# Reordered loads, norms and TensorE queue in a hybrid decoder step

**Profiler page.** One profiled execution on the slowest core, in us unless ns is written; L12 is line 12 of the kernel. 1 busy time (PEld: TensorE's weight loads), 2 busy tenths in 40 slices (PEclk: granted clock), 3 DMA queues, 4 the chain that ended last, 5 costly groups with the idle time before them and its releaser, 6 DMA issues. The chain is left out here.

```text
span 2671.0 us, 42418 instructions
## 1 busy us (share of the span) xinstructions
PE 2304.8 (86%) x12990; PEld 1758.4 (66%) x12990; DVE 1246.3 (47%) x1978; ACT 780.9 (29%) x1376; POOL 694.6 (26%) x723
## 2 busy tenths in 40 slices
PE   8878887489998755998988999588999999999998
PEld 2434443355554333776667777466999999999998
DVE  0776767343332323666656667554211111135554
ACT  1111111033331003555545555321211111123332
POOL 1998998222210430212222121121000000000000
PEclk9988998599999787989979989799999999999999
DMA  7677677798892349436553553221211111122110
GB/s 243 182 238 235 210 236 226 167 137 111 109 116 65 72 133 230 128 111 162 143 123 101 146 152 107 69 92 57 87 47 47 47 45 46 47 73 69 52 56 27
DMA packets 266557, 316.95 MB, mean 119 GB/s; under 512 B 59450, under 2 KB 174564, under 8 KB 266044
## 3 DMA queue, kind: packets, MB, share of 16 engines
q1 hardware_dynamic: 205564, 243.57, 33.3%
q0 software_dynamic: 16768, 44.88, 9.6%
q10 hardware_dynamic: 44048, 26.35, 3.4%
HBM read 283.00 MB, written 36.44 MB: 120 GB/s over the span
## 5 line engine op out<-in xcount | busy, mean ns | idle before, releaser
L382 PE MATMUL pp<-w_in_sb,xT_sb 128*128 128x512 f32 (+3 forms) x864 | 362.7, 581 | 6.2 <-DMA w_in_sb<-in_w_in 6.2
L235 POOL TENSOR_TENSOR key_products<-key_pages,sb_q_rows 128x512 f32<-128x512 f32 x256 | 338.2, 1359 | 38.2 <-DMA key_pages<-in_cache_sb_kv 33.4
L1991 PE MATMUL pg<-h_turned_hi,w_gu_hi 128*128 128x344 f32 x1056 | 338.2, 320 | 10.1 <-DVE h_turned_lo L2039 10.1
L1993 PE MATMUL pg<-h_turned_hi,w_gu_lo 128*128 128x344 f32 x1056 | 338.1, 320 | 0.0
L1992 PE MATMUL pg<-h_turned_lo,w_gu_hi 128*128 128x344 f32 x1056 | 337.8, 320 | 0.0
L382 PEld LDWEIGHTS pp<-w_in_sb,xT_sb 128*128 128x128 f32 (+1 forms) x864 | 159.4, 187 | 200.5 <-issue 193.3
L647 PE MATMUL ph_c<-rows_turned,w_cmp 128*128 128x510 f32 (+1 forms) x576 | 253.1, 567 | 15.5 <-ACT rows_turned L671 12.1
L2034 DVE TENSOR_TENSOR w_gu_lo<-late,w_gu_hi 128x512 fp32r<-128x512 f32 x88 | 60.9, 692 | 402.1 <-ACT w_gu_hi L2004 402.1
L926 POOL TENSOR_SCALAR late<-late 128x128 f32<-128x128 f32 (+3 forms) x64 | 105.2, 1644 | 548.0 <-DVE late L1183 548.0
L2120 PE MATMUL py<-w_down_hi,act_hi 128*128 128x256 f32 x704 | 202.5, 288 | 16.7 <-DVE w_down_lo L2177 16.6
L2102 POOL DMA_DIRECT2D out_y_prompt<-y_rows x32 | 17.5, 545 | 743.1 <-DVE y_rows L2160 743.1
(11 more groups left out here) (282 smaller groups left out, 4258.0 us busy)
## 6 DMA issues: line engine op xcount, KB each, us to landing
key_pages<-in_cache_sb_kv SPq DMA_DIRECT2D x256, 256.0 KB, 3.1
late<-in_cache_sb_kv SPq DMA_DIRECT2D x256, 256.0 KB, 3.0
late<-in_w_gate_up SPq DMA_DIRECT2D x88, 256.0 KB, 2.9
late<-in_cache_nsa_kv SPq DMA_DIRECT2D x128, 128.0 KB, 5.9
late<-in_cache_nsa_kv POOLq DMA_DIRECT2D x128, 128.0 KB, 5.5
late<-in_w_down SPq DMA_DIRECT2D x4, 2816.0 KB, 10.8
w_in_sb<-in_w_in SPq DMA_DIRECT2D x5, 2048.0 KB, 17.7
scratch_T_hi<-turned_hi ACTq DMA_DIRECT2D x8, 896.0 KB
```

What stands on the lines that cost most here:

```text
L235: eng.tensor_tensor(prod[:, m % PR], kr[:, m % KR], qb[:, b % 2], ALU.mult).then_inc(multiplied, 1)
L382: mm = eng.matmul(pp[0:R, m % 4, 0:b - a], xT[:, u, k, 0:R], w[:, k, a:b], start=(k == 0), stop=(k == KT - 1))
L1991: eng.matmul(pg[:, e, c, 0:CW], w_hi[:, h, j, :], hT_hi[:, k, cols], start=k == 0, stop=False)
L1993: mm = eng.matmul(pg[:, e, c, 0:CW], w_lo[:, h, j, :], hT_hi[:, k, cols], start=False, stop=k == KT - 1)
```

**Timings so far.**

| | before |
|---|---|
| median of 3 runs | 2681.45 us (2676.24 to 2690.98) |
| profiled execution | 2672.62 us |
| its span | 2671.0 us |
| mean granted TensorE clock | 0.918 of full speed |
| busy: PE, DVE, ACT, POOL | 2304.8, 1246.3, 780.9, 694.6 us |
| 60 to 400 us (projection): busy PE, DVE, ACT, POOL of 340 us | 286.6, 243.8, 46.5, 308.7 us |
| prompt attention, first to last score matmul | 1014.5 to 1689.9 us |
| 1250 to 1400 us (attention): busy PE, DVE, ACT, POOL of 150 us | 131.0, 91.8, 75.1, 30.3 us |
| 1700 to 1900 us (output projection and its edges): busy PE of 200 us | 150.45 us |

**Reference program.**

```python
def project(xn, pos, w_in, g_q, g_k):
    p = xn @ w_in
    q = p[..., :OFF_KV].reshape(B, T, NSA_HEADS, HEAD_DIM)
    kv = p[..., OFF_KV:OFF_GATE].reshape(B, T, 3, 2, NSA_KV_HEADS, HEAD_DIM)
    gates = jax.nn.sigmoid(p[..., OFF_GATE:OFF_SB]).reshape(B, T, NSA_HEADS, 3)
    q = rope(rms_norm(q, g_q), pos)
    k = rope(rms_norm(kv[:, :, :, 0], g_k[:, None, :]), pos)
...
def sb_attend(q, q_pos, k, v, k_pos):
    z = jnp.einsum('bthd,bshd->bhts', q, k).astype(jnp.float32) * HEAD_DIM ** -0.5
    mask = k_pos[None, :] < q_pos[:, None]
    log_1m = jnp.where(mask, jax.nn.log_sigmoid(-z), 0.0)
    suffix = lax.cumsum(log_1m, axis=3, reverse=True) - log_1m
    a = jnp.where(mask, jnp.exp(jax.nn.log_sigmoid(z) + suffix), 0.0)
    return jnp.einsum('bhts,bshd->bthd', a.astype(v.dtype), v)

def finish(x, gates, o_cmp, o_slc, o_win, o_sb, g_on, g_os, w_out, g_ffn, w_gu, w_down):
    o_nsa = gates[..., 0:1] * o_cmp + gates[..., 1:2] * o_slc + gates[..., 2:3] * o_win
    mix = jnp.concatenate([rms_norm(o_nsa, g_on), rms_norm(o_sb, g_os)], axis=2).reshape(B, T, MIX_WIDTH)
    h = x + mix @ w_out
    gu = rms_norm(h, g_ffn) @ w_gu
    return h + (jax.nn.silu(gu[..., :D_FF]) * gu[..., D_FF:]) @ w_down
```

**Change tried.**

- Attention: in a slot TensorE multiplies the values of unit s-3 first, then the scores of unit s, then turns unit s-2. Before, the values came last.
- Attention, start: six transfers of the first stick-breaking head go out from the queues of SyncE and ScalarE, not from GpSimd's; two constants of the cached attention are loaded before the values of the other branches.
- Projection: the norms leave GpSimd. ScalarE takes the square root, VectorE the reciprocal; ScalarE waits in its queue for VectorE's sums. The sigmoid of the gates is taken once at the end.
- Output projection: the same for its norms; the loads, weight roundings and the second turning are in another order.

```diff
@@ -234,31 +232,8 @@
                         eng.wait_ge(reduced, m - PR + 1)
                     eng.tensor_tensor(prod[:, m % PR], kr[:, m % KR], qb[:, b % 2], ALU.mult).then_inc(multiplied, 1)
 
-                def row_norm(n):
-                    R, u = rows(n), n % 2
-                    eng.wait_ge(x_squared, n + 1)
-                    eng.tensor_scalar(ss[0:R, u, 1:2], ss[0:R, u, 0:1], 1.0 / D, EPS, ALU.mult, ALU.add)
-                    eng.drain()
-                    eng.tensor_tensor(ss[0:R, u, 1:2], ss[0:R, u, 1:2], half[0:R, 0:1], ALU.pow).then_inc(x_rstd, 1)
-
-                def head_norm(n):
-                    R, u = rows(n), n % 2
-                    eng.wait_ge(qk_summed, n + 1)
-                    eng.tensor_scalar(hss[0:R, u, 0:14], hss[0:R, u, 0:14], 1.0 / HD, EPS, ALU.mult, ALU.add)
-                    eng.drain()
-                    eng.tensor_tensor(hss[0:R, u, 0:14], hss[0:R, u, 0:14], half[0:R, 0:14], ALU.pow).then_inc(qk_rstd, 1)
-
-                row_norm(0)
-                for n in range(NTILE):
-                    if n + 1 < NTILE:
-                        row_norm(n + 1)
-                    for k in (0, 1, 2):
-                        for m in pages(n, k):
-                            multiply(m)
-                    for i, m in enumerate(pages(n, 3)):
-                        if i == 2:
-                            head_norm(n)
-                        multiply(m)
+                for m in range(NPG):
+                    multiply(m)
 
             @block.scalar
...
@@ -266,7 +241,13 @@
                     R, u = rows(n), n % 2
                     eng.wait_ge(x_loaded[u], 16 * (n // 2 + 1))
                     eng.drain()
-                    eng.activation(junk[0:R, :], x[0:R, u, :], ACT.Square, accum_out=ss[0:R, u, 0:1]).then_inc(x_squared, 1)
+                    eng.activation(junk[0:R, :], x[0:R, u, :], ACT.Square, accum_out=ss[0:R, u, 0:1])
+                    if n == 0:
+                        eng.wait_ge(eps_set, 1)
+                    if n >= 2:
+                        eng.wait_ge(x_rstd, n - 1)
+                    eng.drain()
+                    eng.activation(ss[0:R, u, 2:3], ss[0:R, u, 0:1], ACT.Sqrt, scale=1.0 / D, bias=eps[0:R, :]).then_inc(x_rooted, 1)
 
                 def store_rows(n):
                     R, u, t0 = rows(n), n % 2, (n - 1) * P
@@ -323,10 +304,15 @@
                     eng.activation(sq[0:R, 0:8, :].rearrange("p h d -> p (h d)"), pj[0:R, u, 0:512], ACT.Square)
                     kk = pj[0:R, u, 512:1280].rearrange("p (r c e) -> p r c e", r=3, c=2)[:, :, 0, :]
                     eng.activation(sq[0:R, 8:14, :].rearrange("p (r j) d -> p r (j d)", j=2), kk, ACT.Square).then_inc(qk_squared, 1)
-                    eng.activation(g["gates"][0:R, (n - 1) % NTILE, :], pj[0:R, u, GATE0:GATE0 + 24], ACT.Sigmoid)
+                    eng.activation(graw[0:R, (n - 1) % NTILE, :], pj[0:R, u, GATE0:GATE0 + 24], ACT.Copy)
+
+                    eng.wait_ge(qk_summed, n + 1)
+                    eng.activation(hss[0:R, u, 0:14], hss[0:R, u, 0:14], ACT.Sqrt, scale=1.0 / HD, bias=eps[0:R, :]).then_inc(qk_rooted, 1)
                     if n >= 1:
                         store_turned(n - 1)
                 store_rows(TILES)
+                eng.activation(g["gates"][:, 0:TILES, :], graw[:, 0:TILES, :], ACT.Sigmoid)
+                eng.activation(g["gates"][0:NB, TILES, :], graw[0:NB, TILES, :], ACT.Sigmoid)
                 store_turned(TILES)
 
...
@@ -399,6 +385,11 @@
                         eng.tensor_tensor(xT[:, u, 4 * b:4 * b + 4, 0:R], px[:, b, :].rearrange("p (k r) -> p k r", k=4)[:, :, 0:R],
                                           gat[:, 4 * b:4 * b + 4].to_broadcast([P, 4, R]), ALU.mult).then_inc(x_ready, 1)
 
+                def row_rstd(n):
+                    R, u = rows(n), n % 2
+                    eng.wait_ge(x_rooted, n + 1)
+                    eng.reciprocal(ss[0:R, u, 1:2], ss[0:R, u, 2:3]).then_inc(x_rstd, 1)
+
                 def rotate(n):
                     R, u = rows(n), n % 2
                     own = list(pages(n, 3))
@@ -406,7 +397,11 @@
                     eng.tensor_reduce(hss[0:R, u, 0:14], sq[0:R, :, :], AX.X, ALU.add).then_inc(qk_summed, 1)
                     for m in own[0:2]:
                         reduce(m)
-                    eng.wait_ge(qk_rstd, n + 1)
+                    eng.wait_ge(qk_rooted, n + 1)
+                    eng.reciprocal(hss[0:R, u, 0:14], hss[0:R, u, 0:14])
+                    if n + 1 < NTILE:
+                        row_rstd(n + 1)
+                    eng.drain()
                     rs = hss[0:R, u, 0:14].to_broadcast([R, 14, HD])
                     kk = pj[0:R, u, 512:1280].rearrange("p (r c j d) -> p r c j d", r=3, c=2, j=2)
                     eng.tensor_tensor(r1[0:R, 0:8, :], pj[0:R, u, 0:512].rearrange("p (h d) -> p h d", d=HD), rs[:, 0:8, :], ALU.mult)
@@ -449,8 +444,10 @@
                             ins = eng.scalar_tensor_tensor(ts_lo[:, out, :], src, s, ts_hi[:, out, :].bitcast(F32), ALU.mult, ALU.subtract)
                         ins.then_inc(turned_saved, 1)
 
+                eng.memset(eps[:, :], EPS).then_inc(eps_set, 1)
                 eng.wait_ge(gat_loaded, 16)
                 save_xT(0)
+                row_rstd(0)
                 for n in range(NTILE):
                     for k in (0, 1):
...
@@ -857,16 +855,19 @@
                     v = io["sb_p"].rearrange("(t p) (c h d) -> c p t h d", p=P, c=2, h=NH)[1][:, :, bass.ds(h, 1), :]
                     eng.dma_start(vs[:, u], v.rearrange("p t o d -> p t (o d)")).then_inc(values_loaded[u], 16)
 
+                q_rows = io["T_hi"][T_QS * HD:T_QS * HD + HD, :]
+                for half in range(2):
+                    eng.dma_start(qs[HD * half:HD * half + HD, 0].bitcast(F32), q_rows).then_inc(first_loaded, 16)
                 eng.dma_start(masksf[:, :, :], io["c_masks"]).then_inc(masks_loaded, 16)
                 eng.dma_start(cmaskf[:, :, :], io["c_cmask"]).then_inc(masks_loaded, 16)
                 eng.dma_start(rowok[:, :], io["c_rowok"]).then_inc(masks_loaded, 16)
                 eng.dma_start(late[:, 8192:10240], g["z_s"]).then_inc(z_loaded, 16)
+                eng.dma_start(tri[:, :], io["c_tri"]).then_inc(dec_loaded, 16)
+                eng.dma_start(diag[:, :], io["c_diag"].rearrange("a h d -> a (h d)")).then_inc(dec_loaded, 16)
+                load_values(0, 0)
                 for j in range(2):
                     eng.dma_start(vx[:, 0, :, j, 0:HD], io["nsa_p"].rearrange("(t p) e -> p t e", p=P)[:, :, 384 + j * HD:448 + j * HD]).then_inc(vx_loaded, 16)
                     eng.dma_start(vx[:, 1, :, j, 0:HD], io["win_p"].rearrange("(t p) e -> p t e", p=P)[:, :, 128 + j * HD:192 + j * HD]).then_inc(vx_loaded, 16)
-                load_values(0, 0)
-                eng.dma_start(tri[:, :], io["c_tri"]).then_inc(dec_loaded, 16)
-                eng.dma_start(diag[:, :], io["c_diag"].rearrange("a h d -> a (h d)")).then_inc(dec_loaded, 16)
                 load_values(1, 1)
                 eng.dma_start(io["win_p_out"], io["win_p"][SEQ - WINDOW:SEQ, :]).then_inc(row_stored, 16)
 
@@ -907,7 +908,7 @@
                                                  (qn_lo[0:HD], "T_lo", T_QN, nsa_loaded), (qn_lo[HD:P], "T_lo", T_QN, nsa_loaded))[parts]:
                         eng.dma_start(dst[:, u], heads[part][bass.ds(h + t, 1)].rearrange("o d t -> d (o t)")).then_inc(loaded[u], 16)
 
-                load_head(0, 0)
+                load_head(0, 0, slice(6, 10))
                 load_head(1, 1)
 
                 def body(N, kv):
@@ -933,7 +934,10 @@
                 def scores(N, kv, s):
                     u, t, kind, lo, tiles = FRONT[s]
                     if s % H == 0:
-                        eng.wait_ge(sb_loaded[u], N * 96 + 96)
+                        if zero(N) and u == 0:
+                            eng.wait_ge(first_loaded, 96)
+                        else:
+                            eng.wait_ge(sb_loaded[u], N * 96 + 96 * u)
                     if s % H == 1:
                         eng.wait_ge(nsa_loaded[u], N * 64 + 64)
                     if zero(N) and s == 2:
@@ -1037,12 +1041,12 @@
 
                 def body(N, kv):
                     for s in range(U):
+                        kvb = lambda m: kv if m >= 0 else (1 if isinstance(N, int) else 0)
+                        if not (zero(N) and s < 3):
+                            product(N, kvb(s - 3), s - 3)
                         scores(N, kv, s)
-                        kvb = lambda m: kv if m >= 0 else (1 if isinstance(N, int) else 0)
                         if not (zero(N) and s < 2):
                             transposes(N, s - 2)
-                        if not (zero(N) and s < 3):
-                            product(N, kvb(s - 3), s - 3)
                         sample(N * 2 + s // H, s % H)
 
                 def tail(s):
@@ -1075,6 +1079,8 @@
             @block.scalar
             def _(eng):
```

(94 more changed lines are left out.)

**Effect.** Run time went up by 9.9%.

| | before | after |
|---|---|---|
| median | 2686.22 us (2676.24 to 2695.50) | 2964.48 us (2929.01 to 2980.95) |
| ratio | 1 | 1.0993, 95% interval 1.0881 to 1.1104 |
| profiled execution, its span | 2672.62, 2671.0 us | 2980.95, 2979.3 us |
| prompt attention | 1014 to 1690: 676 us | 988 to 2010: 1022 us |
| TensorE there: busy, idle | 592.8, 83.2 us | 809.6, 212.4 us |

The kernel became 10% slower.

A forecast was written before the change was run, and what follows sets the result against it. The prediction took TensorE to pace attention: 2681 us, plus 155 for new stalls, minus 70 for loads and norms, gave 2766 us. It forecast 2765 us, 8 in 10 between 2665 and 2865, slower at 0.80.

The forecast's parts named there:

- The stall: Attention: value products right behind the transposes wait for evictions, 0.7 us for VectorE's, 1.5 for ScalarE's; 277 us gross, +155 net.
- the 120 us that were to be absorbed: Attention: already present idle time and the decode matmuls falling into the stall absorb some 120 of 277 us gross.
- Copies hidden by the decode matmuls: Attention: evictions mostly land during decode matmuls and existing idle time; loses only 20 us, kernel 2631 us; faster 0.14.
- Direct loads at the start of attention: Attention's start: direct loads of the first head take about 22 of the 28.3 us there.
- Norms off GpSimd: Projection: GpSimd loses its powers, 33 us gained; output stage: ScalarE's root and VectorE's reciprocal take about 15 of 27.6 us.

**Why the prediction had the direction and missed the size.**

The main cause of the 10% is the place of the value products: right behind the turning of the same unit, they wait for its copies out of PSUM (157 us for the copies, 36 us for the output copy, in waits of about 1 us), and those waits take TensorE's granted clock in attention from 0.90 to 0.69, which draws out its unchanged instructions from 593 to 810 us. With the old order put back alone the kernel took 2629 us instead of 2964.

- **The stall: right in mechanism, near in size, partly by luck.** The forecast was that TensorE would wait for the copies, longer for ScalarE's than for VectorE's, 277 us gross, and that attention would lose 155 us net. TensorE's idle time in attention grew by 129 us. In one wide slot the wait was 1.74 us where 1.5 had been read off the trace before; the 97 waits for ScalarE's copies averaged 1.2 us, the 49 for VectorE's 0.9. But 36 of the 193 us that the values waited are a wait that was not counted, and the 120 us that were to be absorbed cannot be read from a trace: it shows that 52 us of older waits ahead of the turning went, not how much the decode matmuls hid. With ScalarE's copy ahead of its exponential the waits for ScalarE fell from 115 to 43 us and the kernel to 2820 us, so the exponential was indeed most of what held that copy back. (The 690 us that the prediction gives for the 256 slots are 675 in the trace before, which changes nothing in its sum.)
- **The clock: the term that was missing, and the step that failed.** The sum counted only idle time and took TensorE's instructions at their old durations. They became 217 us longer, more than the whole net loss that was forecast for attention. At either level of the clock they are about as long as before, 0.13 us a record at the upper and 0.24 (0.23 before) at the lower; but 634 of the 1022 us lie at the lower level, against 135 of 676. With six matmuls added in each slot's wait, 213 us of extra work, attention fell from 1022 to 856 us and the clock rose to 0.96: the clock falls because TensorE has no work in those waits. The Trainium skill, "TensorE: Matmul & The Clock Gate", section "What's actually happening", says that "the default state is throttled, and activity releases the throttle"; these numbers agree. In its section "A second HAM failure mode: psum-queue depth-cycling" that page of the Trainium skill tells of a kernel in which short idle times between groups of matmuls make the clock swing; here it swung too, with 47 stretches at the lower level against 14 before, and 180 waits of 1.1 us on average.
- **Copies hidden by the decode matmuls: the strongest argument for faster, wrong.** It needed attention to lose no more than 20 us. The waits of the values alone came to 193 us.
- **A wait that was not foreseen.** VectorE copies the finished outputs of a query tile before the next tile's first product may overwrite them. With the products at the head of the slot TensorE waited 36 us for that. It did so too with the values of four slots ago, where the waits for evictions were down to 1.7 us and the kernel took 2636 us; so this wait alone costs little.
- **Direct loads at the start of attention: predicted 22 us, gained none.** Ahead of the first scores TensorE idled 28.3 us before and 29.2 us after. Before, the key came last; after, the mask constants, for which the first scores wait as well. The trace before already held the limit: VectorE had finished these constants at 1005.7 us and the scores started at 1014.5, so an earlier key could gain at most 8.8 us. After, not even that came: counted from the last matmul of the stage before, the constants' loads went out 2 us later, behind the new loads in SyncE's queue, and VectorE began on the constants 10 us later. Why they landed so much later no run shows. Then 12.3 us go by until the keys of the second branch land, where before 13.0 us were spent on a constant of the cached attention.
- **Norms off GpSimd: near in size.** The projection's last matmul came at 435.8 instead of 461.5 us, 26 us for the predicted 33; TensorE's waits there for the rows that VectorE turns fell from 52 to 28 us. The output stage took 174 instead of 185 us, 11 for the predicted 15; VectorE's wait of 27.6 us for GpSimd's power became 12.9 us for ScalarE's root. That stage's loads and weight roundings changed their order as well, and no run separates the two. In all, the change without the new order gave 56 us by the medians (2685 to 2629 us; 44 by the profiled spans) where 70 had been counted, 22 of them for the loads that gained nothing.

**What to carry to other kernels.**

Between a matmul whose result has to leave PSUM and the matmul that consumes the copy, leave work in TensorE's queue for at least as long as the copy and everything that its engine does ahead of it. Here, moving the consumer ahead of the scores and the turning of its slot cost 335 us by the medians, and in the same place a consumer of results one slot older cost nothing that the runs show (2636 against 2629 us). When a change adds waits to TensorE, count them twice: once as idle time, and once as its other work at the lower clock, by rows at either level. Before moving a load forward, list all waits that end at the same place, since the next of them sets the time.

**What the runs showed of the hardware.**

Waits of about 1 us each, 2.8 us at the longest and 193 us in all in a stretch of 1022 us, went with a mean granted clock of 0.69. The clock was lower behind a wait rather than in it: 1.00 in the 3 us around a wait of 1.74 us, 0.57 in the following 16 us, in which TensorE was busy for 15.24. Over the whole stretch, TensorE had idled 1.7 us on average in the 4 us read ahead of each fall, and 0.08 us ahead of each rise. The same matmul records took 0.13 us at the upper level and 0.23 to 0.24 at the lower one, in both kernels. And TensorE came through attention sooner with 213 us of work added than without, in 856 instead of 1022 us.
